# Moving the load and the sums of one modulation chunk from the head of the first feed-forward stage into its loop

### What does this kernel compute?

```python
c_act = jax.nn.silu(c)                                     # c: (1, 1024)
for i in range(2):
    mod = (c_act @ mod_w[i] + mod_b[i])[:, None, :]        # mod_w[i]: (1024, 9216)
    sh0, sc0, g0, sh1, sc1, g1, sh2, sc2, g2 = jnp.split(mod, 9, axis=-1)
    h = modulate(rms_norm(x, norm_g[i, 0]), sh0, sc0)
    x = x + 0.5 * g0 * swiglu(h, ffn_w_gu[i, 0], ffn_w_down[i, 0])   # 1024 -> 2 x 2816 -> 1024
    ...
```

### What does the change do?

Chunk (0, 5) leaves the place between the head and the first unrolled step. Its halves are loaded one after the other into `xn` (free there until the stage's end), its sums go to `gate`, one or two k-tiles at the end of each loop step (`slow_add`), and TensorE turns it in the last but one step (`turn_slow`). For this the loop is unrolled on VectorE and in GpSimd's loads. The loop's first chunk (0, 7) is asked for only once the first loop step's first weight piece has landed (`raw_landed[2]` at 96). With one chunk fewer in the sequence, the buffers of the others change places (`mod_place`).

```diff
--- before.py
+++ after.py
@@ -166,6 +166,8 @@
 
         x = xres[:, :].rearrange("p (t n) -> p t n", t=TB)
         xnt = xn[:, :].rearrange("p (t n) -> p t n", t=TB)
+        slow_half = xn[:, :].rearrange("p (k n) -> p k n", k=4)
+        slow_acc = gate[:, 0:MCH]
         nth = nthi[:, :].rearrange("p (k s) -> p k s", k=KT)
         ntl = ntlo[:, :].rearrange("p (k s) -> p k s", k=KT)
         hth = hthi[:, :].rearrange("p (b k s) -> p b k s", b=2, k=2)
@@ -291,6 +293,7 @@
         c_landed, g_ready = sem("c_landed"), sem("g_ready")
         acc_step, acc_ready, acc_used, modc_ready = sem("acc_step"), sem("acc_ready"), sem("acc_used"), sem("modc_ready")
         gate_used, csum_done = sem("gate_used"), sem("csum_done")
+        slow_landed, slow_step = [sem("slow_landed0"), sem("slow_landed1")], sem("slow_step")
         x_ready, x_step, sq_done, rstd_v, rstd_done = sem("x_ready"), sem("x_step"), sem("sq_done"), sem("rstd_v"), sem("rstd_done")
         z_ready, zq_done, rboth_v, rboth_done = sem("z_ready"), sem("zq_done"), sem("rboth_v"), sem("rboth_done")
         x_normed = sem("x_normed")
@@ -336,7 +339,9 @@
 
         MOD_HEAD = [(0, 4), (0, 16), (1, 14), None, None]
 
-        MOD_STEP = [((0, 5), (0, 6)), ((0, 17),), ((1, 7),), ((1, 16),), ()]
+        MOD_SLOW = (0, 5)
+        SLOW_STEPS = (1, 2, 3, 3, 4, 5, 6, 6)
+        MOD_STEP = [((0, 6),), ((0, 17),), ((1, 7),), ((1, 16),), ()]
         MOD_LOOP = [(0, 7), (1, 0), (1, 8), None, None]
 
         MOD_TURN = [None, None, None, (1, 17), None]
@@ -348,9 +353,9 @@
 
         def mod_place(c):
 
-            if c > 13:
-                return c % 2
-            return 0 if c == 12 else 1 - c % 2
+            if c > 12:
+                return 1 - c % 2
+            return 0 if c == 11 else c % 2
 
         def mod_turn(c):
 
@@ -633,6 +638,14 @@
                 o = bank(M)
                 for q in range(MCH // P):
                     mm = pe.transpose(o[:, q * P:(q + 1) * P], acc[:, q * P:(q + 1) * P], ident[:, :])
+                mm.then_inc(filled[M], 1)
+
+            def turn_slow():
+
+                pe.wait_ge(slow_step, KT)
+                o = bank(M)
+                for q in range(MCH // P):
+                    mm = pe.transpose(o[:, q * P:(q + 1) * P], slow_acc[:, q * P:(q + 1) * P], ident[:, :])
                 mm.then_inc(filled[M], 1)
 
             def own_chunk(i, lap):
@@ -822,7 +835,9 @@
                 pe.wait_ge(drained[T], n.seen(T))
                 down_block(d8, 0, 0, False, False)
                 turn_inner()
-                if f and gated is not None:
+                if f == 0:
+                    turn_slow()
+                elif gated is not None:
                     turn_gate(gated)
                 w = []
                 o = bank(A)
@@ -1589,6 +1604,8 @@
                 else:
                     ffn_head(f, j, *cols_)
                 ffn_steps(f)
+                if f == 0:
+                    skip_chunk(MOD_SLOW)
                 split(3)
                 inner()
                 split(1)
@@ -2109,6 +2126,17 @@
                 split(1)
                 add_chunk(halves=(1,), of=c)
 
+            def slow_add(k):
+
+                if k % 4 == 0:
+                    dve.wait_ge(slow_landed[k // 4], 16)
+                if k == 0:
+                    e = v.tensor_scalar(slow_acc, slow_half[:, 0, :], cact[:, 0:1], None, ALU.mult)
+                else:
+                    dve.wait_ge(slow_step, k)
+                    e = v.scalar_tensor_tensor(slow_acc, slow_half[:, k % 4, :], cact[:, k:k + 1], slow_acc, ALU.mult, ALU.add)
+                e.then_inc(slow_step, 1)
+
             def ffn_steps(f):
 
                 def step(par, kept):
@@ -2121,15 +2149,12 @@
                     add_chunk(halves=(1,), of=c)
                     inner_lo(par)
 
-                if len(MOD_STEP[f]) == 2:
+                if f == 0:
 
                     split(1)
                     inner()
-                    keep_turned(chunk_at(*MOD_STEP[f][0]))
-                    c = add_chunk(halves=(0,))
                     split(1)
                     inner_lo(0)
-                    add_chunk(halves=(1,), of=c)
                 elif MOD_LOOP[f]:
                     c = add_chunk(halves=(0,))
                     inner()
@@ -2142,6 +2167,17 @@
                     inner_lo(0)
                     if MOD_STEP[f]:
                         keep_turned(chunk_at(*MOD_STEP[f][0]))
+                if f == 0:
+
+                    for k in range(2 * TURNS):
+                        step(1 - k % 2, chunk_at(*MOD_LOOP[0]) + 4 * (k - 1))
+                        for q in range(KT):
+                            if SLOW_STEPS[q] == k:
+                                slow_add(q)
+                    for q in range(KT):
+                        if SLOW_STEPS[q] == 2 * TURNS:
+                            slow_add(q)
+                    return
                 c = 2 if MOD_LOOP[f] else 0
                 turns = TURNS - bool(MOD_TURN[f])
                 with dve.Fori(0, turns) as i:
@@ -2185,6 +2221,8 @@
                 inner()
                 split(1)
                 inner_lo(1)
+                if f == 0:
+                    keep_turned(chunk_at(*MOD_SLOW))
                 if c:
 
                     add_chunk(halves=(1,), of=c)
@@ -2815,6 +2853,12 @@
                     pool.dma_start(mbuf[mod_place(c.first)][h], src[:, 4 * h:4 * h + 4, bass.ds(chunk * MCH, MCH)])\
                         .then_inc(mod_landed[mod_place(c.first)][h], 16)
 
+            def load_slow(h):
+
+                src = d["mod_w"][MOD_SLOW[0]].rearrange("(k p) n -> p k n", p=P)
+                pool.dma_start(slow_half, src[:, 4 * h:4 * h + 4, MOD_SLOW[1] * MCH:(MOD_SLOW[1] + 1) * MCH])\
+                    .then_inc(slow_landed[h], 16)
+
             def load_own_chunk(layer, chunk, i, behind=(), halves=(0, 1)):
 
                 src = d["mod_w"][layer].rearrange("(k p) n -> p k n", p=P)
@@ -2907,7 +2951,7 @@
             def banks_of(f, gated=True):
 
                 skip(a=11, b=11, t=14 - (f == 0),
-                     m=2 * (f == 0) + len(MOD_STEP[f]) + sum(bool(m[f]) for m in (MOD_HEAD, MOD_TURN, MOD_NINTH, MOD_LAST)) + (2 * TURNS if MOD_LOOP[f] else 0)
+                     m=3 * (f == 0) + len(MOD_STEP[f]) + sum(bool(m[f]) for m in (MOD_HEAD, MOD_TURN, MOD_NINTH, MOD_LAST)) + (2 * TURNS if MOD_LOOP[f] else 0)
                      + gated)
 
             def join(two_norms=False):
@@ -2937,11 +2981,18 @@
             load_chunk(*MOD_HEAD[0])
             pool.wait_ge(w_hi, 7)
             load_chunk(*MOD_STEP[0][0])
-            load_chunk(*MOD_STEP[0][1])
-            load_loop(0)
+            pool.wait_ge(raw_landed[2], 96)
+            for e in range(2 * TURNS):
+                if e == SLOW_STEPS[4]:
+                    pool.wait_ge(slow_step, 4)
+                    load_slow(1)
+                load_chunk(MOD_LOOP[0][0], MOD_LOOP[0][1] + e)
+                if e == 1:
+                    pool.wait_ge(nt_lo, 4)
+                    load_slow(0)
             load_chunk(*MOD_NINTH[0])
 
-            pool.wait_ge(acc_step, 11 * KT)
+            pool.wait_ge(acc_step, 10 * KT)
             pool.dma_start(band.rearrange("p g t s -> p (g t s)"), d["band"]).then_inc(band_landed, 16)
             pool.dma_start(mixed.rearrange("p k s -> p (k s)"), broadcast(d["bsum"], KT * S)).then_inc(shift_landed, 16)
             load_chunk(*MOD_LAST[0], behind=1)
```

### What did one profiled run look like?

How to read it: one execution, slowest core, us unless ns; L and a number is a source line. 1 busy time by engine, 2 the same in 40 slices (tenths; PEclk the granted TensorE clock), 3 DMA queues, 4 the chain that set the end, 5 groups by cost and what they waited for, 6 DMA issues and landing times.

```text
span 1353.6 us, 17828 instructions
## 1 busy us (share of the span) xinstructions
PE 1322.1 (98%) x6262; PEld 1077.4 (80%) x6262; DVE 947.8 (70%) x1128; ACT 641.0 (47%) x847; POOL 151.8 (11%) x234
## 2 busy tenths in 40 slices
PE   5999999899999999999999999999999999999998
PEld 3678888788888888888878788888887778888886
DVE  3788888879888788887777665465786557554442
ACT  3344334454333643334666643435655654644442
POOL 3110001200001100000231100001026000000000
PEclk9999999999999999999999999999999999999999
DMA  9999988399887789875554386555545434465540
GB/s 325 333 350 333 310 294 280 124 344 312 304 300 231 269 286 334 302 261 182 193 170 125 126 291 205 186 187 193 167 145 195 157 124 160 142 225 188 188 169 31
DMA packets 186743, 305.92 MB, mean 226 GB/s; under 512 B 8661, under 2 KB 135045, under 8 KB 186553
## 3 DMA queue, kind: packets, MB, share of 16 engines
q1 hardware_dynamic: 165576, 224.63, 49.6%
q0 software_dynamic: 21104, 80.46, 17.0%
HBM read 303.99 MB, written 1.06 MB: 225 GB/s over the span
## 4 chain that ended last, share of the span: by engine, by line
PE 89%; DVE 4%; ACT 2%; DMA 2%; issue 1%; POOL 0%; POOLq 0%; SPq 0%; DVEq 0%; ACTq 0%
PE ps L526 27%; PE ps L528 27%; PE ps L527 27%; DVE wlo L1928 1%; PE ps L608 1%; PE ps L644 1%; DVE arena L1969 1%; DMA raw<-in_ffn_w_gu 1%; PE ps L635 1%; DMA arena<-in_mod_w 1%; PE ps L681 1%; ACT whi L1315 1%; PE ps L971 1%; PE ps L993 0%; PE ps L617 0%
## 5 line engine op out<-in xcount | busy, mean ns | idle before, releaser
L1928 DVE TENSOR_TENSOR wlo<-raw,whi 128x2048 fp32r<-128x2048 f32 x212 | 481.6, 2295 | 96.3 <-ACT whi L1315 88.5
L526 PE MATMUL ps<-whi,nthi 128*128 128x512 f32 (+1 forms) x1264 | 506.2, 400 | 5.0 <-DVE ntlo L2368 1.8
L528 PE MATMUL ps<-whi,ntlo 128*128 128x512 f32 (+1 forms) x1264 | 493.5, 390 | 0.0
L527 PE MATMUL ps<-wlo,nthi 128*128 128x512 f32 (+1 forms) x1264 | 492.5, 390 | 0.0
L1315 ACT ACTIVATE whi<-raw 128x2048 fp32r<-128x2048 f32 x212 | 397.5, 1909 | 80.0 <-DMA raw<-in_ffn_w_gu 29.3
L526 PEld LDWEIGHTS ps<-whi,nthi 128*128 128x128 f32 x1264 | 238.5, 189 | 54.3 <-issue 5.7
L528 PEld LDWEIGHTS ps<-whi,ntlo 128*128 128x128 f32 x1264 | 238.3, 189 | 51.3
L527 PEld LDWEIGHTS ps<-wlo,nthi 128*128 128x128 f32 x1264 | 238.9, 189 | 45.2
L1969 DVE SCALAR_TENSOR_TENSOR arena<-arena,cact 128x512 f32<-128x512 f32 x238 | 178.8, 751 | 10.2 <-DMA arena<-in_mod_w 2.5
L526 PE MATMUL ps<-whi,hthi 128*128 128x512 f32 x440 | 172.9, 393 | 0.3 <-issue 0.3
L528 PE MATMUL ps<-whi,htlo 128*128 128x512 f32 x440 | 171.6, 390 | 0.0
(11 more groups left out here) (292 smaller groups left out, 868.0 us busy)
## 6 DMA issues: line engine op xcount, KB each, us to landing
raw<-in_ffn_w_gu SPq DMA_DIRECT2D x176, 512.0 KB, 5.2
arena<-in_mod_w POOLq DMA_DIRECT2D x72, 1024.0 KB, 6.6
raw<-in_ffn_w_down SPq DMA_DIRECT2D x88, 512.0 KB, 5.6
raw<-in_w_in SPq DMA_DIRECT2D x44, 512.0 KB, 4.6
raw<-in_w_gate_up SPq DMA_DIRECT2D x44, 512.0 KB, 4.9
raw<-in_diff_w_qkv SPq DMA_DIRECT2D x24, 512.0 KB, 4.6
raw<-in_w_down SPq DMA_DIRECT2D x22, 512.0 KB, 5.7
raw<-in_diff_w_o SPq DMA_DIRECT2D x8, 512.0 KB, 4.1
```

The source lines that it names most:

```text
L526: pe.matmul(o, hi, wh, start=start, stop=False)
L527: pe.matmul(o, hi, wl, start=False, stop=False)
L528: return pe.matmul(o, lo, wh, start=False, stop=stop)
L1928: v.tensor_tensor(wlo[:, s * PIECE:(s + 1) * PIECE], raw[:, r * PIECE:(r + 1) * PIECE], hi, ALU.subtract).then_inc(w_lo, 1)
```

### How long did it take before?

| | before |
|---|---|
| median of 3 runs | 1356.36 us |
| the profiled execution's own time | 1355.27 us |
| its span | 1353.6 us |
| mean granted TensorE clock | 0.996 |
| busy: TensorE matmul / VectorE / ScalarE / GpSimd | 98% / 70% / 47% / 11% |
| share of TensorE in the chain that ended last | 89% |
| DMA, mean over the span | 226 GB/s |
| the first feed-forward stage | about 28 to 235 us |

### What happened to the run time?

The kernel now needs 1.0% more time.

The change made the kernel slower: 1369.86 us (four runs, 1368.34 to 1371.56) against 1356.36 us, a ratio of 1.0102 with a 95% interval of 1.0085 to 1.0120. That is 13.5 us more, where 3.4 us less had been forecast. The profiled execution took 1371.56 us, with a span of 1369.9 us.

A forecast was written before the change was run, and what follows sets the result against it. The first feed-forward stage's steady step was taken as bound by TensorE. Gains of 2.4 us (wait) and 1.7 us (slow records), together 4.1, less 0.7 us for DMA, gave 1356.4 - 3.4 = 1353.0 us, range 1350.8 to 1356.8.

The forecast's parts named there:

- TensorE's wait of 2.4 us for a chunk's sums near 98 us: First feed-forward stage, 83 to 100 us: TensorE's one wait, for VectorE's sums ahead of turning a modulation chunk, goes; 2.4 us.
- 1.7 us of slow matmuls behind it: First feed-forward stage, 100 to 117 us: the slow records behind the wait go, 8 records at 0.21 us, 1.7 us.
- DMA takes 0.7 us back for loads that now come in a row: First stage up to 117 us: loop's first two chunks and half the moved one asked for in a row; 0.7 us lost.
- the sums of the next chunk are done before TensorE asks: First stage: taking out one chunk's 5.7 us of VectorE sums gets the next chunk's sums done before TensorE asks.
- the moved sums fit into VectorE's free time in the loop: Six loop steps: returning sums take at most 1.5 us a step, where VectorE has 2.8 us free of 17.3.
- five megabytes issued together are the strongest way to a loss: First loop steps: chunk loads delay weights, TensorE waits and the clock drops again; no gain or a loss, 1357.5 us.
- the chance of 0.12 for a slower kernel: Whole kernel: 0.12 slower, beside 0.57 faster and 0.31 within 0.2%.
- later stages keep their order: Stages after the first feed-forward stage: their order is unchanged; no term for them in the sum.
- The gain of 3.4 us: Whole kernel: 4.1 us gained in the first stage less 0.7 us for DMA, 1356.4 to 1353.0 us.

### Why was the prediction wrong?

The forecast was 1353.0 us, 3.4 us faster; the kernel took 1369.86 us, 13.5 us slower. The forecast was a sum of three terms: TensorE's wait of 2.4 us for a chunk's sums near 98 us goes, so do 1.7 us of slow matmuls behind it, and DMA takes 0.7 us back for loads that now come in a row. The step that failed is the last one: it took 0.7 us for the head, where the loads in a row cost 4.4 us for one megabyte alone, and had nothing at all for the new wait in GpSimd's program, which cost 9.7 us.

**The main cause** is a wait in GpSimd's program of loads. The moved chunk shares one buffer between its two halves, so the second half can be asked for only when four of its sums are done. The change puts this wait ahead of the loads of chunks (0, 11) and (0, 12), which need nothing of it. GpSimd stood there for 38.4 us (to 169.6 us) while the DMA share fell to 0.53, and then asked for 5 MB at once. Weights asked for right behind took 23.55 us to land, VectorE stood before their split, TensorE waited 8.2 us and went on slowly for a moment (matmuls 0.43 us apart instead of 0.23 us from 210.1 to 211.9 us, mean granted clock 0.85 from 207 to 224 us). With the wait and the load put behind those two chunks, and nothing else changed, the kernel took 1359.77 us against 1355.92 us for the kernel before on the same chip, 3.9 us slower instead of 13.5: 9.7 us are this. A hold of about the same length put into the kernel before at the same place, which moves nothing and lets 4 MB out at once, cost 7.0 us (1362.57 against 1355.58 us). I had costed the moved load by its bytes and sums, and had not followed what stands behind it in the same engine's order.

**The second cause** is the moved chunk's first half, asked for at 84 us behind four other megabytes asked for since 73 us. Asking for it behind chunk (0, 9), at 112 us, took 1359.77 us down to 1355.41 us: 4.4 us, and the kernel is then level with the one before. 9.7 + 4.4 us is 14.1 us, 0.6 us more than the loss, which is within the scatter of the medians.

**Why a burst starves the weights so much**: the DMA engines are full, but the chunk loads get most of them. The queues of the changed kernel from 175 to 190 us:

```profile
DMA packets 2280, 5.73 MB, mean 382 GB/s; under 512 B 95, under 2 KB 1146, under 8 KB 2279
...
q0 software_dynamic: 1197, 4.64, 81.8%
q1 hardware_dynamic: 1082, 1.08, 22.4%
```

Of 5.73 MB the chunk queue (q0) moved 4.64 and the weight queue (q1) 1.08, with nearly as many packets each, 1197 and 1082: a chunk packet is 3.9 KB here (4.64 MB / 1197) and a weight packet 1.0 KB. These are rows of gate and up pieces; at 1.08 MB in 15 us the 2 MB of them in a step would take some 28 us, where a step of TensorE takes 17.3 us. The first burst looks the same: from 84 to 90 us 464 chunk packets and 471 weight packets, 1.77 and 0.52 MB. The Trainium skill, page "DMA: Bandwidth & Descriptors", section "Queues, rings and completion order", says that each DMA engine takes turns between the queues it has work for, a packet at a time. The counts of this trace agree, if its packets are those of the page, which has some 9 to 17 descriptors in a typical one; no run here shows that. The counts of the kernel before with the hold put in agree roughly (1306 and 1106 packets, 5.02 and 1.10 MB from 170 to 186 us). No run changed the size of a packet, so this account of the starving is read from counts and not shown by an experiment. In the kernel before, from 78 to 96 us, the chunk loads come one at a time (at 78, 86 and 93 us), and the weight queue has most of the bytes:

```profile
DMA packets 3445, 6.11 MB, mean 339 GB/s; under 512 B 145, under 2 KB 2563, under 8 KB 3443
...
q1 hardware_dynamic: 2787, 3.53, 57.7%
q0 software_dynamic: 656, 2.56, 42.0%
```

That kernel has a burst of its own, four loads from 60 to 69 us, and the same picture there, less evenly: from 66 to 72 us 435 chunk packets moved 1.65 MB and 582 weight packets 0.58 MB.

Point by point:

- That the sums of the next chunk are done before TensorE asks, and that the wait of 2.4 us goes: right, but no full gain. TensorE was full from 83 to 100 us, and no version of the change had that wait; yet with the moved chunk's loads left out altogether TensorE still waited 2.1 us at 108 us, for the product of gate and up. What was really saved there is the slow matmuls, since the clock stayed at 1.00 behind that wait.
- That the moved sums fit into VectorE's free time in the loop: right. With the loads left out and the sums kept the kernel took 1354.51 us, a ratio of 0.9996 (0.9986 to 1.0005).
- That the loads asked for in a row cost 0.7 us: this term was mis-sized. The loads issued together in the head cost 4.4 us for one of the five megabytes; in the trace of the changed kernel, TensorE's wait there is 5.1 us, where 2.4 us were saved. I knew that weights had taken 13.26 us beside chunk loads, and priced the row of loads at 0.7 us all the same.
- That five megabytes issued together are the strongest way to a loss, at 1357.5 us: the mechanism was right, and it acted twice. It was priced at 4.5 us against the forecast, about one wait of the old size with its slow matmuls, and the chance of 0.12 for a slower kernel was too low. The second burst, which costs more, I did not see, though the wait that makes it stands in the diff.
- That later stages keep their order: right; 14.7 of the 16.3 us between the spans are there when the first stage ends.
- The gain of 3.4 us itself: with both halves asked for behind the other chunks and (0, 8) held until the second loop step's first weight piece has landed, TensorE is 3.6 us ahead at the end of the loop, which is near the forecast sum; but 0.6 us of that is the turning of the moved chunk, which is still to come there. By the end of the stage 1.5 us are left, and the measured ratio of 0.9990 (0.9977 to 1.0002) doesn't show a gain. Two waits that the kernel before does not have take back the other 1.5 us, 0.6 us for a product and 0.9 us for the sums of chunk (0, 14); whether they would go with another order there wasn't tried.

### What carries over to other kernels?

When a transfer is moved into another engine's list of loads, read what stands behind its wait as well as what the transfer costs: a wait for one buffer holds back every load behind it, and what was held comes out at once. The loads of a background stream should be asked for one by one, each by its own buffer, and behind the weights that are needed next; full DMA engines say nothing of whose bytes they move, so look at the queues' megabytes in the stretch before the stall. A stretch in which DMA is half idle while the compute engine is full (here a share of 0.53 from 152 to 169 us) can be the sign of a hold, and its price appears later (here from 190 us on).

### What did the runs show of the hardware?

Where both queues had a backlog they got about the same number of packets in the changed kernel (1197 and 1082 in 15 us, 464 and 471 in 6 us of the first burst), so that bytes went by packet size, 3.9 to 1.0; in the kernel before the counts lay further apart (435 and 582 from 66 to 72 us). The weight queue was left with 72 GB/s (1.08 MB in 15 us) of 382 GB/s from 175 to 190 us. And a stall of TensorE costs more than its length: behind the wait of 5.1 us the matmuls came 0.43 us apart instead of 0.23 us from 113.1 to 116.5 us, which in this kernel is 1.6 us more (8 of them at 0.2 us each); behind the longer one of 8.2 us only four or five did; behind a wait of 1.8 us in the version with both halves asked for later the granted clock stayed at 1.00.
